# Layer norm of a convolution mixer: the sums over channel chunks by TensorE in all token blocks

### What is the reference?

```python
def layer_norm(x, g, b):
    mu = jnp.mean(xf, axis=-1, keepdims=True)
    var = jnp.mean(jnp.square(xf - mu), axis=-1, keepdims=True)
    y = (xf - mu) * lax.rsqrt(var + EPS) * g + b

def conv_mixer(h, w_pw1, b_pw1, w_dw, b_dw, ln_g, ln_b, w_pw2, b_pw2):
    ...
    u = layer_norm(u, ln_g, ln_b)
    return jax.nn.silu(u) @ w_pw2 + b_pw2

def reference(...):
    x = x + g1[:, None, :] * y
    h = modulate(rms_norm(x, norm_ffn_g[i]), sh2, sc2)
    x = x + g2[:, None, :] * grouped_moe(h, router_w, router_bias, ...)
```

### What was edited?

In blocks 1 to 3 TensorE now sums all eight chunks for the mean and all eight squares for the variance, as f32 products into one bank, as it did in block 0. GpSimd's additions and the tiles `vsum` and `qsum` go. The squares have a buffer of eight chunks in place of two, so ScalarE no longer waits between them; in block 0 too the variance begins only when all eight squares are there.

```diff
-                sq = bb("sq", [P, 2, TB])
+                s_sq = bb("s_sq", [P, KD, TB])
...
-                vsum, qsum = bb("vsum", [P, TB]), bb("qsum", [P, TB])
...
+                sq = s_sq
...
-                    sum_v(pool, 1)
                     for q in range(NB):
                         if q:
                             store_x1(pool, q - 1, 1)
                             store_h2(pool, q - 1, 1)
-                        if q < NB - 1:
-                            sum_squares(pool, q + 1)
                         store_x1(pool, q, 0)
-                        if q == NB - 1:
-                            store_h2(pool, q, 0)
-                        else:
-                            store_h2(pool, q, 0)
-                            if q < NB - 2:
-                                sum_v(pool, q + 2)
+                        store_h2(pool, q, 0)
...
                 def mean(pe, q):
-                    if q == 0:
-                        for k in range(KD):
-                            pe.wait_ge(v_in[0][k], 16)
-                            last = pe.matmul(ps_m[:], ones_mean[:], vt[:, 0, k, :], start=(k == 0), stop=(k == KD - 1))
-                        last.then_inc(mean_full, 1)
-                    else:
-                        pe.wait_ge(vsum_step, NSUM * q)
-                        pe.wait_ge(ln1_done, KD * q)
-                        pe.matmul(ps_m[:], ones_mean[:], vsum[:], start=True, stop=True).then_inc(mean_full, 1)
+                    pe.wait_ge(ln1_done, KD * q)
+                    for k in range(KD):
+                        pe.wait_ge(v_in[q % 2][k], 16 * (q // 2 + 1))
+                        last = pe.matmul(ps_m[:], ones_mean[:], vt[:, q % 2, k, :], start=(k == 0), stop=(k == KD - 1))
+                    last.then_inc(mean_full, 1)
 
                 def variance(pe, q):
-                    if q == 0:
-                        for k in range(KD):
-                            pe.wait_ge(sq_done, k + 1)
-                            pe.matmul(ps_v[:], ones_mean[:], sq[:, k % 2, :], start=(k == 0), stop=(k == KD - 1)).then_inc(
-                                var_full if k == KD - 1 else sq_used, 1)
-                    else:
-                        pe.wait_ge(qsum_step, NSUM * q)
-                        pe.wait_ge(std_done, q)
-                        pe.matmul(ps_v[:], ones_mean[:], qsum[:], start=True, stop=True).then_inc(var_full, 1)
+                    pe.wait_ge(std_done, q)
+                    pe.wait_ge(sq_done, KD * (q + 1))
+                    for k in range(KD):
+                        last = pe.matmul(ps_v[:], ones_mean[:], sq[:, k, :], start=(k == 0), stop=(k == KD - 1))
+                    last.then_inc(var_full, 1)
...
                 def squares(act, q, k):
                     act.wait_ge(ln1_done, KD * q + k + 1)
...
-                    act.activation(sq[:, k % 2, :], vt[:, q % 2, k, :], ACT.Square).then_inc(sq_done, 1)
+                    act.wait_ge(var_full, q)
+                    act.activation(sq[:, k, :], vt[:, q % 2, k, :], ACT.Square).then_inc(sq_done, 1)
```

More of the change, by code:

```diff
@@ L856, in mean @@
                 def mean(pe, q):
-                    if q == 0:
-                        for k in range(KD):
-                            pe.wait_ge(v_in[0][k], 16)
-                            last = pe.matmul(ps_m[:], ones_mean[:], vt[:, 0, k, :], start=(k == 0), stop=(k == KD - 1))
-                        last.then_inc(mean_full, 1)
-                    else:
-                        pe.wait_ge(vsum_step, NSUM * q)
-                        pe.wait_ge(ln1_done, KD * q)
-                        pe.matmul(ps_m[:], ones_mean[:], vsum[:], start=True, stop=True).then_inc(mean_full, 1)
-                def variance(pe, q):
-                    if q == 0:
-                        for k in range(KD):
-                            pe.wait_ge(sq_done, k + 1)
-                            pe.matmul(ps_v[:], ones_mean[:], sq[:, k % 2, :], start=(k == 0), stop=(k == KD - 1)).then_inc(
-                                var_full if k == KD - 1 else sq_used, 1)
-                    else:
-                        pe.wait_ge(qsum_step, NSUM * q)
-                        pe.wait_ge(std_done, q)
-                        pe.matmul(ps_v[:], ones_mean[:], qsum[:], start=True, stop=True).then_inc(var_full, 1)
+                    pe.wait_ge(ln1_done, KD * q)
[3 more added lines that the diff above has]
+                    last.then_inc(mean_full, 1)
+                def variance(pe, q):
+                    pe.wait_ge(std_done, q)
[3 more added lines that the diff above has]
+                    last.then_inc(var_full, 1)
                 def pointwise2(pe, q, i, h):
```

### Where does the old version spend its time?

One profiled execution on the slowest core, in us unless ns is written; L12 is line 12 of the kernel. 1 busy time (PEld: TensorE's weight loads), 2 busy tenths in 40 slices (PEclk: granted clock), 3 DMA queues, 4 the chain that ended last, 5 costly groups with the idle time before them and its releaser, 6 DMA issues.

```text
span 1863.7 us, 25641 instructions
## 1 busy us (share of the span) xinstructions
PE 1713.2 (92%) x8081; PEld 1386.4 (74%) x8082; DVE 894.3 (48%) x1179; ACT 581.0 (31%) x807; POOL 377.1 (20%) x507
## 2 busy tenths in 40 slices
PE   6899999999997388989846999999999999999997
PEld 2577778898886166767735887888888788888885
DVE  1412115555545555435266585474657763544222
ACT  2511125232222334423130353252436441322110
POOL 0000000111211442241101122232223222221211
PEclk9999999999998688989956999999999999999999
DMA  9553433443533614243234558474757772622111
GB/s 323 196 180 111 152 121 98 112 111 89 121 74 63 203 46 137 79 147 113 79 147 173 194 210 306 135 293 179 279 200 279 288 271 96 227 84 85 56 56 34
DMA packets 140470, 286.39 MB, mean 154 GB/s; under 512 B 13904, under 2 KB 72320, under 8 KB 140416
## 3 DMA queue, kind: packets, MB, share of 16 engines
q1 hardware_dynamic: 109872, 186.02, 30.2%
q0 software_dynamic: 30544, 99.64, 15.7%
HBM read 235.27 MB, written 58.20 MB: 157 GB/s over the span
## 4 chain that ended last, share of the span: by engine, by line
PE 38%; DMA 4%; DVE 4%; issue 3%; DVEq 1%; ACT 0%; POOL 0%; POOLq 0%
PE bank L1422 12%; PE bank L1424 11%; PE bank L1423 11%; PE bank L1417 2%; DMA acc<-out_dram,aidx 2%; DMA out_dram<-acc,sidx 2%; PE bank L1482 1%; DVE wi_l L1282 1%; PE bank L1446 1%; DMA xg<-h_scratch,idx 0%; DVE acc L1591 0%; DVE xT_l L1568 0%; DVE wo_l L1286 0%; DVEq L1270 0%; DVE ysb L1588 0%
## 5 line engine op out<-in xcount | busy, mean ns | idle before, releaser
L1422 PE MATMUL bank<-wi_h,xT_h 128*128 128x512 f32 x752 | 298.6, 397 | 8.4 <-issue 6.7
L1424 PE MATMUL bank<-wi_h,xT_l 128*128 128x512 f32 x752 | 294.6, 392 | 0.0
L1423 PE MATMUL bank<-wi_l,xT_h 128*128 128x512 f32 x752 | 294.5, 392 | 0.0
L345 PE MATMUL bank<-hT_h,w_h 128*128 128x512 f32 x512 | 204.0, 398 | 0.0
L347 PE MATMUL bank<-hT_h,w_l 128*128 128x512 f32 x512 | 199.6, 390 | 0.0
L346 PE MATMUL bank<-hT_l,w_h 128*128 128x512 f32 x512 | 199.6, 390 | 0.0
L1422 PEld LDWEIGHTS bank<-wi_h,xT_h 128*128 128x128 f32 x752 | 142.1, 189 | 37.8 <-issue 9.6
L1424 PEld LDWEIGHTS bank<-wi_h,xT_l 128*128 128x128 f32 x752 | 141.9, 189 | 30.1
L1423 PEld LDWEIGHTS bank<-wi_l,xT_h 128*128 128x128 f32 x752 | 142.2, 189 | 28.3
L1282 DVE TENSOR_TENSOR wi_l<-wi,wi_h 128x1024 fp32r<-128x1024 f32 x128 | 150.4, 1222 | 12.5 <-ACT wi_h L1300 6.0
L1422 PE MATMUL bank<-wo_h,hidT_h 128*128 128x512 f32 x376 | 151.2, 402 | 3.7 <-DVE hidT_l L1574 3.7
(11 more groups left out here) (225 smaller groups left out, 3031.2 us busy)
## 6 DMA issues: line engine op xcount, KB each, us to landing
wi<-in_moe_w_in_dram SPq DMA_DIRECT2D x128, 512.0 KB, 6.3
wo<-in_moe_w_out_dram SPq DMA_DIRECT2D x64, 512.0 KB, 5.4
w1r<-in_conv_w_pw_dram SPq DMA_DIRECT2D x32, 512.0 KB, 4.1
uv<-in_w_ada_dram SPq DMA_DIRECT2D x6, 2048.0 KB, 8.5
ada<-in_w_ada_dram SPq DMA_DIRECT2D x6, 2048.0 KB, 9.2
u_scratch<-u_st POOLq DMA_DIRECT2D x32, 256.0 KB, 2.6
uv<-u_scratch SPq DMA_DIRECT2D x64, 128.0 KB, 4.6
v_scratch<-uv POOLq DMA_DIRECT2D x64, 128.0 KB, 3.8
```

Of the source, the lines that this page charges most:

```text
L345: pe.matmul(ps, a_h, b_h, start=first, stop=False)
L1422: pe.matmul(ps, a_h, b_h, start=first, stop=False)
L1423: pe.matmul(ps, a_h, b_l, start=False, stop=False)
L1424: return pe.matmul(ps, a_l, b_h, start=False, stop=last)
```

### How long did it take before?

| what | value |
|---|---|
| time, median of 3 runs | 1867.47 us (1867.41 to 1867.77) |
| the profiled execution's own time | 1866.07 us |
| its span | 1863.7 us |
| busy: TensorE, VectorE, ScalarE, GpSimd | 1713.2, 894.3, 581.0, 377.1 us |
| 592 to 661.5 us, ahead of block 0's products | TensorE busy 23.2 us, clock 0.68 |
| 661.5 to 721 us, block 0 | TensorE busy 59.45 us, clock 0.92 |
| 721 to 784 us, block 1 up to its sixth half tile | TensorE busy 57.7 us, clock 0.92 |
| 784 to 846 us, up to the same place in block 2 | TensorE busy 56.5 us, clock 0.89 |
| eight transposes in block 0, 701.75 to 702.68 us | 0.93 us |
| three multiplications by rstd at 782.18 us, GpSimd idle | 1.90 us |
| GpSimd's additions for block 1's mean | 650.68 to 662.6 us |
| the variance's matmuls of block 0 (f32, two passes each) | 625.47 us, 7.71 us |

### What was expected?

TensorE was taken to bound the kernel from the second pointwise product's first half tile to its stage's end. 37.8 - 15.4 - 2.6 = 19.8 us slower, taken as 18 us, gave 1885.5 us, range 1876 to 1893.

### Faster or slower?

Slower: a run takes 0.53% more time than it did.

The kernel after takes 1877.99 us (1873.43 to 1880.73), the kernel before 1867.47 us in the same comparison: ratio 1.0053, 95% interval 1.0039 to 1.0066, so 7 to 12 us slower. A second comparison of the same two programs gave 1876.60 against 1867.41 us, ratio 1.0039 (1.0023 to 1.0056). So single traces are read by their stretches.

The account below looks back on a forecast made before the run.

Parts of the forecast that it names:

- TensorE bounds the stretch, and each added matmul is paid in full: Second pointwise product to its stage's end: TensorE is busy throughout; 42 added f32 matmuls at 0.90 us cost 37.8 us.
- its sum of 19.8 us: Whole kernel: 37.8 us of matmuls less 15.4 us of waits and clock less 2.6 us ahead of block 0.
- GpSimd's additions for the next mean hold back r2: Blocks 1 and 2: with r2 early, 5.3 us of wait and 2.4 us of low clock go in each, 15.4 us.
- The stretch ahead of block 0 becomes 2.6 us shorter, by freeing VectorE: Ahead of block 0: some four multiplications by rstd freed of GpSimd's work, 4.3 us, less 1.7 us for delayed rstd.
- the later variance: Ahead of block 0: the variance begins only after the eighth square and delays rstd by about 1.7 us.
- The clock as the way to "not slower": Three blocks: sums keep TensorE's clock up, returning some 13 us more, about 1870 us; chances: same 0.03, faster 0.01.
- the three shares of 0.92, 0.92 and 0.89: Parts of full speed granted to TensorE's clock over 185 us in the three blocks; full speed would return some 13 us.
- the cheaper matmuls: Added sums: a matmul inside a run of its kind may cost nearer 0.85 us, so 18 us, not 19.8 us.

### Why was the prediction right on the direction and too high on the size?

The change costs time because TensorE bounds these blocks and the 42 added f32 matmuls stand in its queue at 0.857 us each, 36 us. It costs only 10.5 and 9.2 us by the medians of two comparisons because most of that comes back: 16 to 18 us are waits for h2, with the low clock behind them, that GpSimd's additions for the mean had caused, and 4 to 5 us come from the stretch ahead of block 0, mostly because VectorE no longer works beside those additions. One half of the change was timed alone: with the mean's sums alone by TensorE the kernel took 1860.19 us against 1869.52 us (ratio 0.9947, 0.9931 to 0.9964), faster. The variance's half was not; by the difference of the ratios to the kernel before it costs 17 to 20 us, give or take 4 us, of which its 21 matmuls make 18.0 us.

The forecast was 1885.5 us, 18 us slower; measured were 1877.99 us, 10.5 us slower by the medians. Below, "the loop" is the stretch from block 0's first bias product (the last product of a half tile) to the first transposes behind block 3, and a "half-speed stretch" a run of 4 to 8 products at the lower clock with no wait ahead of it. The steps of the forecast, one by one:

- **TensorE bounds the stretch, and each added matmul is paid in full.** Right. It was priced at 0.90 us from one half tile, 37.8 us for 42; the traces show 0.857 us, 36.0 us, and with the mean's matmuls made twice 24 more cost 20.6 us. The forecast had allowed for this when it took 18 us in place of its sum of 19.8 us, so it is no part of the miss. The Trainium skill, in "FP8 and Floating Point Precision", section "TensorE Precision Notes", says that a true FP32 product makes four passes through the array. The trace agrees: an f32r product of the same 512 columns comes every 0.227 us, and 0.857 us is 3.8 times that.
- **GpSimd's additions for the next mean hold back r2 (the factor of the second norm), h2 (its output) and so TensorE's transposes, and the clock is low behind each wait.** Right. Both waits are gone in the kernel after, and also with the mean's sums alone by TensorE. The forecast gave 15.4 us for them. In one trace of the kernel before they are 10.8 us of waits and 4.9 us of clock, 15.7 us; in a second trace, 5.3 + 8.4 us of waits and 4.6 us of clock, 18.3 us. The forecast took one execution's wait as the size of the term, where the wait is what is left between a chain of fixed length (19.7 to 19.9 us from the issue of the chunk loads to the transposes, in both blocks and both traces) and a TensorE whose clock varies.
- **Moving the additions behind r2 is not enough.** With the additions placed behind r2 and nothing else changed, the kernel gained 0.2% (ratio 0.9979): TensorE then waited 4.7 and 7.0 us for the sum itself. The chunk loads are issued 15.4 us ahead of the place of block 2's mean; the first addition starts 7.2 us behind the issue, and the seven take 12.8 us there, beside VectorE's second norm. Summing on TensorE takes the additions off both chains.
- **The stretch ahead of block 0 becomes 2.6 us shorter, by freeing VectorE.** Right in kind, too small: from the first matmul of block 0's mean to its first bias product the kernel after takes 4.0 us less in one pair of traces and 5.1 us in the other. The forecast had the eight multiplications by rstd, 4.3 us (measured 13.47 to 9.19 us), less 1.7 us for the later variance (measured 2.8 us: the square root starts 21.2 us after the first mean matmul before, 24.0 us after). It left out the splitting of w2 into high and low parts, which VectorE does in the same stretch. The two splittings just ahead of the multiplications took 5.37 us before and 3.64 us after, 6.16 and 2.69 us in the second pair of traces. GpSimd was not yet adding chunks then, so this part is not the additions' doing, and its cause was not tested. The share of the additions was measured twice: with the mean's sums alone by TensorE and the old buffer of squares the stretch took 52.3 us in place of 56.1 us, and with the additions alone put back into the kernel after it grew by 3.7 us (one execution), of which 0.8 us lay ahead of the first product.
- **The clock as the way to "not slower".** It did not carry. The clock of one block rose from 0.91 to 0.98, by the vanished wait, which was counted, and by one half-speed stretch less in that block; but over the whole loop there are four such stretches of 1.6 us in each trace of either kernel, and with the mean's matmuls made twice there were four again. With the mean's sums alone by TensorE there were two, in one trace; no run explains that. The price of this way was also misread: the three shares of 0.92, 0.92 and 0.89 come to 16.6 us of lost time, of which 4.8 us were counted, so 12 us and not 13 us were left, and the cheaper matmuls were already in the 18 us. It led to some 1874 us, not to 1870 us.

In the first pair of traces the spans differ by 14.1 us: the loop makes +20.1 (36.0 us of matmuls less 15.7 us are 20.3 us), the stretch ahead of block 0 makes -4.0, and the time ahead of the first mean matmul -2.1 us. Of the 3.9 us that the forecast lay above that, 0.3 us belong to the waits, 1.4 us to the stretch ahead of block 0, and 2.1 us to the time ahead of it, which the forecast put at nothing. In the second pair the spans differ by 9.8 us: +17.3 (36.0 less 18.3 us are 17.7 us), -5.1, and -1.5 us ahead of the first mean matmul and -1.0 us behind the loop; here the waits make 2.9 us of the miss. The medians differ by less than the first pair because of the spread of executions. The term of the waits came out at 15.4 against 15.7 us because it was read from the same execution; the second gave 18.3 us. And the measured time lay only 2 us above the lower end of the forecast's range. The part ahead is open: in the three traces in which GpSimd sums the mean TensorE's wait ahead of the first mean matmul is 15.5 to 16.6 us, in the five others 14.1 to 14.8 us, also in the one with the additions put back ahead of block 0, so that they are not its reason. It was not tried further.

VectorE and GpSimd slow each other down where both read two operands from SBUF: an addition on GpSimd takes 1.28 us alone and 2.12 us beside the second norm, a multiplication on VectorE 0.62 us alone and 1.75 us beside the additions (the last four of block 0's eight). The Trainium skill, in "SBUF — State Buffer", section "Who interferes with whom", says that the port pair the two engines share is an exclusive lock, and that a VectorE instruction with two SBUF inputs contends with a GpSimd instruction that reads SBUF. The trace agrees in the main: a multiplication and an addition by turns would take 0.62 + 1.28 = 1.90 us, and 1.75 us was measured.

### What carries over to other kernels?

Give a sum to the bounding engine only where it shortens a chain on which that engine already waits. Here both halves of the change add the same 21 matmuls, 18.0 us. The mean's half got 16 to 18 us back from the waits and 3.7 us from the stretch ahead of block 0, and the kernel gained 9 us with it (two half-speed stretches fewer, 3.2 us in its one trace, are part of that, and their reason is open). The variance's half lost 17 to 20 us, since nobody waited for its additions: the kernel before has no wait for them in the loop. Time such halves apart before keeping or dropping the change. And read a wait as the gap between two chains: price it from the chain's fixed length, not from one execution's idle time, and add what the clock takes behind it.

### What did the hardware show that was not expected?

- A TensorE wait of 5.3 to 8.4 us costs another 2.2 to 2.6 us behind it, at the lower of the two clock levels (transposes 1.97 us in place of 1.09 us), so its price is about 1.3 to 1.5 times what the list of waits shows (two waits in each of two traces). The Trainium skill, in "TensorE: Matmul & The Clock Gate", section "HAM oscillation — how this bites in real kernels", describes this pattern of a wait for data and a restart at the lower clock, and the trace agrees.
- Without any wait, runs of 4 to 8 products are also at the lower clock, behind router products of 16 columns, some with transposes in between, and not in the same blocks in two traces of the same program (712, 722, 785 and 794 us in one trace of the kernel before, 712, 721, 834 and 895 us in the other). Each costs about 1.6 us. One of them, in the second trace of the kernel before, where the duration of a product goes from 0.39 to 0.63 us with no idle time ahead:

```profile
831.07 1.96 PE L910 MATMUL bank<-rw,h2T 128*128 128x16 f32 x16
...
833.67 0.39 PE L888 MATMUL bank<-w_h,s_h 128*128 128x512 f32 x1
833.89 0.48 PE L889 MATMUL bank<-w_l,s_h 128*128 128x512 f32 x1
834.18 0.63 PE L890 MATMUL bank<-w_h,s_l 128*128 128x512 f32 x1
834.60 0.63 PE L888 MATMUL bank<-w_h,s_h 128*128 128x512 f32 x1
```
